# Sums of squares of two norms as two rounded products each, with GpSimd making the remainder

**Profile.** The page is one execution under the profiler, slowest core; times in us unless marked ns, Lnnn a source line. Parts: engine busy times, 40 slices in busy tenths (PEclk is TensorE's granted clock), DMA queues, the critical chain, the costliest instruction groups (busy, mean ns, idle before and its releaser), DMA issues. The chain is left out here.

```text
span 876.5 us, 13099 instructions
## 1 busy us (share of the span) xinstructions
PE 837.7 (96%) x4781; PEld 661.6 (75%) x4781; DVE 609.5 (70%) x712; ACT 471.5 (54%) x861; POOL 476.7 (54%) x363
## 2 busy tenths in 40 slices
PE   2799899999999999999999999999999999999997
PEld 2578687777877777876777777778788888887885
DVE  3888863798694897776887857996401265697775
ACT  7677333876345776436855437754454641333452
POOL 6053665455564545563454654666778712236884
PEclk9999999999999999999999999999999999999999
DMA  9912011102110120120121013151211561202222
GB/s 322 353 39 61 1 49 49 49 1 73 49 49 25 49 70 4 49 73 17 32 73 34 17 49 121 51 166 49 73 48 54 208 207 48 85 25 97 97 96 96
DMA packets 75586, 68.11 MB, mean 78 GB/s; under 512 B 3652, under 2 KB 65156, under 8 KB 75524
## 3 DMA queue, kind: packets, MB, share of 16 engines
q1 hardware_dynamic: 75408, 67.25, 23.9%
q10 hardware_dynamic: 116, 0.03, 0.0%
HBM read 58.88 MB, written 8.39 MB: 77 GB/s over the span
## 5 line engine op out<-in xcount | busy, mean ns | idle before, releaser
L647 POOL TENSOR_TENSOR w_lo<-w_raw,w_hi 128x512 fp32r<-128x512 f32 x140 | 189.8, 1357 | 250.1 <-ACT w_hi L1225 249.1
L959 PE MATMUL pj<-b_hi,w_hi 128*128 128x512 f32 x712 | 298.9, 420 | 2.2 <-issue 1.3
L961 PE MATMUL pj<-b_hi,w_lo 128*128 128x512 f32 x712 | 279.6, 393 | 0.0
L960 PE MATMUL pj<-b_lo,w_hi 128*128 128x512 f32 x712 | 278.7, 391 | 0.0
L959 PEld LDWEIGHTS pj<-b_hi,w_hi 128*128 128x128 f32 x712 | 134.2, 189 | 43.7 <-issue 12.5
L961 PEld LDWEIGHTS pj<-b_hi,w_lo 128*128 128x128 f32 x712 | 134.0, 188 | 29.8
L960 PEld LDWEIGHTS pj<-b_lo,w_hi 128*128 128x128 f32 x712 | 134.6, 189 | 25.8 <-issue 3.1
L1225 ACT ACTIVATE w_hi<-w_raw 128x512 fp32r<-128x512 f32 x132 | 82.8, 627 | 54.8 <-PE pj L961 50.4
L628 POOL TENSOR_TENSOR w_raw<-w_raw,w_raw 128x512 f32<-128x512 f32 x66 | 94.6, 1433 | 3.5 <-DMA w_raw<-in_w_in 0.6
L708 POOL TENSOR_TENSOR wb_lo<-wb_raw,wb_hi 128x512 fp32r<-128x512 f32 x16 | 22.7, 1420 | 63.3 <-ACT wb_hi L1295 63.3
L1240 ACT ACTIVATE p<-sp,cols 128x1024 f32<-128x1024 f32 (+7 forms) x64 | 46.9, 738 | 0.8
(11 more groups left out here) (290 smaller groups left out, 1637.6 us busy)
## 6 DMA issues: line engine op xcount, KB each, us to landing
w_raw<-in_w_in SPq DMA_DIRECT2D x96, 256.0 KB, 4.0
x_in<-in_x SPq DMA_DIRECT2D x8, 512.0 KB, 7.6
ada<-in_w_ada SPq DMA_DIRECT2D x16, 256.0 KB, 7.0
ada<-in_w_ada SPq DMA_DIRECT2D x8, 512.0 KB, 7.9
ada_g<-in_w_ada SPq DMA_DIRECT2D x8, 512.0 KB, 3.7
res<-in_x SPq DMA_DIRECT2D x8, 512.0 KB, 4.0
out_x<-rows_o SPq DMA_DIRECT2D x7, 512.0 KB, 2.9
o_kepta<-oa SPq DMA_DIRECT2D x4, 512.0 KB, 6.2
```

The source lines that it names most:

```text
L647: pool.tensor_tensor(w_lo[slot(v)][:, :], raw[:, :], w_hi[slot(v)][:, :].bitcast(F32), ALU.subtract).then_inc(s_wlo, 1)
L959: pe.matmul(bank[:, :], wh, part(bh, kk), start=(fresh and kk == 0), stop=False, skip_group_check=True)
L960: pe.matmul(bank[:, :], wh, part(bl, kk), start=False, stop=False, skip_group_check=True)
L961: last = pe.matmul(bank[:, :], wl, part(bh, kk), start=False, stop=(kk == 3), skip_group_check=True)
```

**Old kernel.**

- median of 3 runs: 877.77 us (877.36 to 878.13)
- span of the profiled execution, first to last instruction: 876.5 us
- TensorE matmuls busy: 837.7 us, 96%
- VectorE, ScalarE, GpSimd busy: 70%, 54%, 54%
- mean granted TensorE clock, share of full: 0.993

**Task.**

```python
def rms_norm(x, gain):
    xf = x.astype(jnp.float32)
    xf = xf * lax.rsqrt(jnp.mean(xf * xf, axis=-1, keepdims=True) + RMS_EPS)
    return (xf * gain.astype(jnp.float32)).astype(x.dtype)
...
        o_a = rms_norm(o_a, hg_norm_gain[l].reshape(HG_HEADS, HG_VAL_DIM))
...
        o_b = rms_norm(o_b, diff_norm_gain[l].reshape(DIFF_HEADS, 2 * DIFF_HEAD_DIM)) * (1.0 - lam_init)
```

**Modification.** ScalarE writes, besides each square, a rounded copy of it; GpSimd subtracts that copy from the square, which leaves the remainder; TensorE multiplies both, in the rounded format, by the ones, and adds them in the same bank. GpSimd does each remainder in its queue just ahead of a weight block, two products after the one in which ScalarE squares. TensorE's sums, and what follows them on VectorE and ScalarE, move to later slots. The new semaphores' definitions are left out.

```diff
--- before.py
+++ after.py
@@ -110,17 +110,18 @@
 TR_AT = [(8, 9), (13, 14), (18, 19), (23, 24), (28,), (33,), (37,), (41,)]
 PV_AT = [11, 16, 21, 26, 30, 35, 39, 43]
 DVT_AT = (0, 3)
-SSB_AT = (34, 50)
-CLIPB_AT, SQB_AT, OVERB_AT, ROOTB_AT, FINB_AT = (30, 46), (31, 47), (42, 51), (45, 53), (47, 54)
+SSB_AT = (36, 53)
+CLIPB_AT, SQB_AT, OVERB_AT, ROOTB_AT, FINB_AT = (30, 46), (31, 47), (42, 54), (45, 56), (47, 57)
 GATEB_AT, MULB_AT = (10, 13), (11, 14)
 F_AT = (10, 12)
 F_SCALE_AT = (10, 15)
 LEV_AT = [18, 23, 28, 32, 37, 41, 45, 48]
 PAIR_AT = [s + 1 for s in LEV_AT[1:]]
-VT_AT, KT_AT, ST_AT, O_AT, SSA_AT = (21, 26), (50, 51), (53, 54), (56, 57), (61, 63)
-CLIPA_AT, SQA_AT, OVERA_AT, ROOTA_AT, FINA_AT = (58, 59), (59, 60), (63, 70), (73, 73), (75, 76)
+VT_AT, KT_AT, ST_AT, O_AT, SSA_AT = (21, 26), (50, 51), (53, 54), (56, 57), (64, 66)
+CLIPA_AT, SQA_AT, OVERA_AT, ROOTA_AT, FINA_AT = (58, 59), (59, 60), (68, 71), (73, 73), (75, 76)
 GATEA_AT, MULA_AT = (25, 28), (26, 29)
 GATEA_0, MULA_0 = (30, 33), (31, 34)
+LOW_LEAD = 2
 SUM_HIGH_AT = {16: M6, 20: M5, 24: M7, 28: M4}
 SUM_LOW_AT = {17: M6, 21: M5, 26: M7, 30: M4}
 EVICT_AT = {19: (2, 0), 23: (2, 1), 27: (3, 0), 29: (3, 1)}
@@ -129,6 +130,15 @@
 GATE_SUM_AT = [4 * ROUND_SLOTS + e for e in (12, 13, 23, 24, 27, 30, 33, 38)]
 GATE_AT = 4 * ROUND_SLOTS + 43
 PIECES = [(0, 2), (2, 4), (4, 8)]
+
+
+def squares_low(n):
+
+    out = []
+    for h in range(HEADS):
+        out += [("a", h, e) for e in range(2) if n == (ROUND_SLOTS * h + SQA_AT[e]) // 2 + LOW_LEAD]
+        out += [("b", h, e) for e in range(2) if n == (ROUND_SLOTS * (h + 1) + SQB_AT[e]) // 2 + LOW_LEAD]
+    return out
 
 
 def units(m):
@@ -253,6 +263,10 @@
         va_tok = block_at("va_tok", 46)
         p0 = [block_at(f"p0_{n}", 47 + n) for n in range(2)]
         p1 = block_at("p1", 49)
+        sqa_hi = block_at("sqa_hi", 41, 1, F32R)
+        sqa_lo = block_at("sqa_lo", 37, 1, F32R)
+        sqb_hi = block_at("sqb_hi", 49.5, 0.5, F32R)
+        sqb_lo = [block_at(f"sqb_lo{e}", (54, 49)[e], 0.5, F32R) for e in range(2)]
         at = block_at("at", 50)
         gate_b = block_at("gate_b", 51)
         oa = block_at("oa", 52)
@@ -694,8 +710,21 @@
                 pool.wait_ge(s_wq[j // 2][2 * (j % 2) + kh], 16)
                 split(v, 0, w_raw[j // 2][2 * (j % 2) + kh])
             first_sum(2)
+            def square_low(kind, h, e):
+
+                if kind == "a":
+                    pool.wait_ge(s_sqah, 2 * h + e + 1)
+                    pool.tensor_tensor(part(sqa_lo, e), part(k, e), part(sqa_hi, e).bitcast(F32),
+                                       ALU.subtract).then_inc(s_sqal, 1)
+                else:
+                    pool.wait_ge(s_sqbh, 2 * h + e + 1)
+                    pool.tensor_tensor(sqb_lo[e][:, :], (sig, p1)[e][:, 0:HALF], sqb_hi[:, :].bitcast(F32),
+                                       ALU.subtract).then_inc(s_sqbl, 1)
+
             for g in range(2, GROUPS):
                 for m in range(PROD):
+                    for kind, h, e in squares_low(PROD * g + m):
+                        square_low(kind, h, e)
                     weights(g, m)
                 if g + 1 < GROUPS:
                     first_sum(g + 1)
@@ -836,11 +865,15 @@
                         if cc > 0:
                             last = pe.matmul(dst, st[:, (cc - 1) * P:cc * P], q[:, cs], start=False, stop=True)
                 elif name == "ssa":
-                    pe.wait_ge(s_sqa, 2 * h + n + 1)
-                    last = pe.matmul(by[:, :], ones[:, :], k[:, n * HALF:(n + 1) * HALF], start=True, stop=True)
+                    pe.wait_ge(s_sqah, 2 * h + n + 1)
+                    pe.matmul(by[:, :], ones[:, :].bitcast(F32R), part(sqa_hi, n), start=True, stop=False)
+                    pe.wait_ge(s_sqal, 2 * h + n + 1)
+                    last = pe.matmul(by[:, :], ones[:, :].bitcast(F32R), part(sqa_lo, n), start=False, stop=True)
                 elif name == "ssb":
-                    pe.wait_ge(s_sqb, 2 * h + n + 1)
-                    last = pe.matmul(bx[:, :], ones[:, :], (sig, p1)[n][:, 0:HALF], start=True, stop=True)
+                    pe.wait_ge(s_sqbh, 2 * h + n + 1)
+                    pe.matmul(bx[:, :], ones[:, :].bitcast(F32R), sqb_hi[:, :], start=True, stop=False)
+                    pe.wait_ge(s_sqbl, 2 * h + n + 1)
+                    last = pe.matmul(bx[:, :], ones[:, :].bitcast(F32R), sqb_lo[n][:, :], start=False, stop=True)
                 last.then_inc(s_unit[name], 1)
 
 
@@ -1349,6 +1382,9 @@
                 for h, e in recurrence(m, SQA_AT):
                     act.wait_ge(s_clipa, 2 * h + e + 1)
                     act.activation(part(k, e), part(k, e), ACT.Square, scale=DOWN).then_inc(s_sqa, 1)
+                    act.wait_ge(s_sqa, 2 * h + e + 1)
+                    act.wait_ge(s_unit["o"], 2 * h + 2)
+                    act.activation(part(sqa_hi, e), part(k, e), ACT.Copy).then_inc(s_sqah, 1)
                 for h, e in recurrence(m, ROOTA_AT):
                     act.wait_ge(s_rva, 2 * h + e + 1)
                     act.activation(part(rms, e), part(rms, e), ACT.Sqrt).then_inc(s_rta, 1)
@@ -1356,6 +1392,12 @@
                     act.wait_ge(s_clipb, 2 * h + e + 1)
                     t = (sig, p1)[e][:, 0:HALF]
                     act.activation(t, t, ACT.Square, scale=DOWN).then_inc(s_sqb, 1)
+                    act.wait_ge(s_sqb, 2 * h + e + 1)
+                    if e:
+                        act.wait_ge(s_unit["ssb"], 2 * h + 1)
+                    else:
+                        act.wait_ge(s_comb, row_no(h, 4) + 1)
+                    act.activation(sqb_hi[:, :], t, ACT.Copy).then_inc(s_sqbh, 1)
                 if m in SUM_HIGH_AT:
                     e = SUM_HIGH_AT[m]
                     if e == M6:
```

More of the change, by code:

```diff
@@ L388, in build @@
         s_sqa = sem("s_sqa")
+        s_sqah, s_sqal = sem("s_sqah"), sem("s_sqal")
+        s_sqbh, s_sqbl = sem("s_sqbh"), sem("s_sqbl")
         s_rva, s_rvb = sem("s_rva"), sem("s_rvb")
```

**Forecast.** The prediction took TensorE, busy 96% of the span, to bound the kernel. It summed -6.6 us saved, +10.5 and +4.3 us of waits to about +8, some perhaps overlapping: 885 us, range 873 to 891.

**After the run.** New time over old: 1.0658, so slower.

The changed kernel takes 935.97 us (935.15 to 937.0) against 877.95 us: 1.0658 times as long (95% interval 1.0643 to 1.0673). The forecast was 885 us, 873 to 891. The direction was right, the size far too small.

What follows compares the result with a forecast made beforehand.

Steps and rivals of the forecast that it cites:

- TensorE bounds the kernel and a rounded sum saves 0.41 us: TensorE's norm sums: two rounded products take 0.46 us instead of 0.87 per half; sixteen halves give back 6.6 us.
- GpSimd's remainder holds the weight block at attention's second half: Attention's norm, second half: square, copy and remainder delay a weight block, then evictions; 3.5 us in three heads, 10.5 us.
- The way out that the forecast named: VectorE's clip comes two us earlier once the sums move, so waits mostly vanish: 872 us; chance of faster 0.22.
- the recurrence's norm costs 1.4 us in three heads, for the copy ahead of the exponentials: Copy delays exponentials and TensorE's next scores by 0.6 us; the moved sum (0.87) no longer fills time; 4.3 us in all.
- The two losses that were priced: TensorE's waits behind GpSimd's remainder at attention's second half, 10.5 us, and behind the recurrence's copy, 4.3 us.

**Why the forecast had the direction and missed the size.**

**The main cause.** The change saves 6.6 us of TensorE's work and makes TensorE stand idle 47 us more (85.5 us of the span for 38.8), because in-order queues of three other engines now hold what TensorE needs; slower stretches of its clock behind the longest waits cost about 17 us on top. Two late tails and one early remainder do it, and each was undone alone. With the second half of attention's norm (sum, reciprocal, root, finish) back in its old slots the kernel took 918.8 us instead of 936.0. With one reciprocal of the recurrence's norm three slots earlier it took 918.3. With GpSimd's remainders two products later in its queue it took 915.7. With all three it took 893.4, 42.6 us less, where the three gains singly come to 55.2: with the second half's sum back in its old slot and its remainder later, TensorE waits 10.1 us for that remainder. And with the later slots alone, the float32 sums kept, the kernel before went from 877.7 to 920.3 us.

**That TensorE bounds the kernel and a rounded sum saves 0.41 us: right.** A float32 sum took 0.87 us of TensorE; the two rounded products that replace it start 0.23 us apart and take 0.46.

**That GpSimd's remainder holds the weight block at attention's second half: right in mechanism, somewhat high in size.** The forecast was 3.5 us in each of three heads, of which 1.3 for the late weight block; the chain held TensorE 2.9 us there, 1.0 at that block and 1.9 at the key transposes. The square came at 256.43, the remainder at 257.81, the weight block's own remainder ended at 261.21, and the product that needs it started at 261.35; ScalarE waited 4.33 us for the next sum of blocks, and the second key transposes waited 1.76 us for its eviction. The way out that the forecast named, VectorE's clip two us earlier, came in part: the square ran 0.72 us ahead of a weight product of TensorE that it had followed by 0.46 us, so 1.2 us earlier, and that was not enough.

**That the recurrence's norm costs 1.4 us in three heads, for the copy ahead of the exponentials: the wrong link, and one head short.** There the same chain through GpSimd and ScalarE is at work as at attention's: two late weight blocks (1.1 and 0.6 us), ScalarE idle 4.50 us for a sum of blocks, attention's first transposes 1.76 us late, a product with the values 0.7 us late. TensorE fell 4.6 us further behind the kernel before, in four heads, not three: the attention of every head runs beside its own recurrence's norm. The copy's own cost, 1.4 to 1.6 us a head and so the size that was priced, showed only when the remainders stood later in the queue. The two losses that were priced came to 14.8 us; moving the remainders alone took 20.3 us away.

**The step that failed: the forecast priced what the sums' earlier parts hold up, and took the later slots of the sums, reciprocals and roots as free.** (A slot is a half product of TensorE; every engine goes through its work in the order of the slots.) They are the larger part: alone they cost 42.6 us, and the whole change 58.0.

- The last reciprocal of attention's norm takes 3.35 us and its second step 1.7. In slot 54 it stands behind the state updates of the recurrence, and ends at 278.1 us in the second round. ScalarE's root, in slot 56, stands ahead of the eviction of the recurrence's output in ScalarE's queue: ScalarE idles 6.62 us for it, then 1.60 us for the finish that still reads the gate's buffer. TensorE waits 4.41 us for the bank and loses 6.1 us against the kernel before, in three heads.
- The two reciprocals of the recurrence's norm, in slots 68 and 71 where they were in 63 and 70, both run between the maxima of a row block of attention and its combine. In the first head the combine of that block ends at about 192.1 us, and TensorE waits 3.2 us for it (up to 4.2 in another); it does so in four heads.

That ScalarE, VectorE and GpSimd hold later, ready work behind a waiting instruction is also what the Trainium skill says in the page "PSUM — Partial Sum Buffer", section "Engine vs sequencer instructions": their queues are "strict FIFO". The trace agrees: ScalarE idled 6.62 us, to 278.15, while a finished bank (the transposed block that goes to `va_tok`) had waited for its eviction since 275.2 and that of the output since 276.7.

**The clock, which the forecast left out.** Behind the 4.41 us wait the granted clock of the next 7.5 us was 0.78: for a part of that stretch the engine ran at 1.2 instead of 2.4 GHz. In it the pairs of 128x128 matmuls of the output product started 0.43 us apart, against 0.22 to 0.23 us ahead of the wait. Behind the waits of about 3.2 us for the combine it was 0.78 over 7.8 us in one head and 0.53 over 7.3 us in the next; behind a wait of 1.76 us (264.72) it stayed at 1.00. Over the span the mean granted clock fell from 0.993 to 0.975. TensorE idled 46.7 us more and the sums gave back 6.6; of the 56.9 us between the spans that leaves about 17 for the slower stretches, and the fall of the mean clock gives as much (2.5% of 933.4 us less 0.7% of 876.5). The Trainium skill, page "TensorE: Matmul & The Clock Gate", section "HAM oscillation — how this bites in real kernels", describes waits for data between groups of matmuls that make the engine start the next group at half rate; the trace agrees, with the 0.78 and 0.53 behind the long waits and 1.00 in a stretch without one (257 to 278 us).

**What the later slots bought.** With the products and remainders but the old slots the kernel took 902.9 us, and TensorE waits 7.4 us at the recurrence's sums for their remainders; those waits are gone in the changed kernel. The same move of the slots, alone, costs 42.6 us.

**What to carry to other kernels.**

A slot that is moved later moves a wait as well: for each instruction that goes later, read what stands behind it in the same queue, and which bank or buffer that releases, not only who reads its result. A shared engine that supplies the bounding one (here GpSimd's weight blocks) should get new work behind what is nearly due, with its own input long ready; a wait of three to four microseconds in the bounding engine cost 1.7 to 3.4 us more in its clock here. And where two changes come in one, run each alone: here the saving of 6.6 us, the remainders and the slots were three different prices, and they did not simply add.

**What was not expected of the hardware.**

The same program can take clearly different times, with a different granted clock. With the later slots alone, one run's span was 910.4 us at a mean granted clock of 0.984, four others 918.2 to 920.3 us at 0.967 to 0.969; with the remainders later in the queue, 909.4 and 910.0 at 0.980 and 0.979 stand beside 917.8 twice at 0.969. The kernel before, whose TensorE hardly waits in the rounds over heads, had spans of 874.6 to 877.1 us in the same comparison. Not every kernel with long waits spreads so: the four spans of the changed kernel, with the same waits, lie within 933.4 to 935.2 us. So a kernel with waits of three to four microseconds in TensorE can be less sure in its time, by 8 to 10 us in these two; what decides it is not shown.
